# The x chunks of the SSD stage: high and low part of the input streamed side by side under one standing weight

## The chip, the core and the metric

The kernel runs on one core of a Trainium2 chip. The metric is the time of one execution on the device in microseconds (us); three runs of the kernel before gave 2785.11 to 2786.41 us, median 2785.78 us. A core has a matrix engine (PE, with PEld for its weight loads), a vector engine (DVE), a scalar engine (ACT), GpSimd (POOL) and a queue engine for transfers (SP). Each works through its own list of instructions in order and waits at semaphores.

## What is computed

One inference step of two identical layers on 128 context and 128 latent tokens (256 in all), width 2048. Each layer normalises and modulates its input, multiplies it by one wide input projection, and feeds two branches: windowed attention, and a bidirectional Mamba-2 scan (SSD) over 64 heads in 8 groups. The change concerns the SSD input `xs`, 4096 of the columns of the projection:

```
h = rmsnorm(x, norm_g) * (1 + scale) + shift
q, k, v, z_a, xbc, z_s, dt_f, dt_b, g_a, g_s = split_cols(h @ w_in, IN_SPLITS)
xbc = silu(centred_conv(xbc, conv_w, conv_b))        # depthwise, 5 taps
xs, b_ssm, c_ssm = split_cols(xbc, (SSD_WIDTH, BC_WIDTH, BC_WIDTH))
```

All is in 32-bit floats. A product of 32-bit accuracy is made of three products of rounded operands: weight and input are split into a high and a low part, and PE adds w_high*h_high, w_high*h_low and w_low*h_high.

## The kernel before, in words

**Halves and chunks.** Each projection is cut into chunks of 512 columns, and a chunk into eight "halves" (a tile of 128 x 1024 words, two blocks of 128 weight rows with 512 columns). SP loads a half into `raw`, ACT rounds it into `w_h` (the high copy, L445), DVE subtracts to make `w_l` (the low part, L450), and PE multiplies. `w_h` and `w_l` are rings of four, so ACT can be at most four halves ahead of PE (`w_used`).

**Two forms of chunk.** In a "tok" chunk the input stands in the array and the 512 weight columns stream past (L472, L473, L484): 12 matmuls of 512 columns per half. In a "ch" chunk (L477, L478, L488) the weights stand, 128 columns at a time, and the 256 tokens stream past: 16 matmuls with `w_h` (each block once with `hT_h`, once with `hT_l`) and 8 with `w_l`, 24 of 256 columns. All three products add up in one place, four blocks of 128 x 256 in two banks of PSUM.

**The SSD stage** is a loop over eight bodies, g = 0 to 7, each with 16 halves: first the x chunk of group g ("ch", banks `PM[0:2]`), then its z chunk ("tok", banks `PM[2:4]`). Between the halves every engine has a table of steps: after half i it does the entries at i. From body 1 on these do the scan of the group before, q = g-1. The entries that matter below:

- ACT: the decay factors, four exponentials per body (L1267) with their clamps (L1259); the third and fourth (steps 8 and 10) wait until PE has used the tile they overwrite (y_part). `conv` (L1313, step 11) reads the finished x chunk, applies the middle tap and the bias and writes `X`; `silu` (L1320, step 15); `squares` (L1288, after it), the sums for the norm, which wait for DVE's `add_y`. Then comes the high copy of the next body's first half.
- DVE: `M` (three L1502, steps 5, 7, 9, 11), the other four taps of the convolution (L1546, steps 12 and 13), the end of y for group q (`add_y`, three L1502, step 15), `y_lo` (L1768, step 8).
- PE: `y_start` (L750, step 0), `y_diag` (L750, steps 5, 7, 9, 11), `final_states` (L750, step 14, into banks `A[2:4]`).
- POOL: two multiplications for y and for the states (L2051, L2057) after DVE's last `M`.

In body 0 there is no scan yet; there PE forms the C-B products of the eight groups (`cb`, steps 4 to 11, in the four banks of `A` in turn), and DVE and ACT copy them out. After body 7 the PS stage goes on with chunks of the "tok" form and carries the steps of q = 7.

Of the kernel before, what the change touches and what calls it, by code (L numbers as in the profile page):

```python
# [20 lines left out]
P = 128  # L21
# [240 lines left out]
def build(nc, a, o):  # L262
    with ExitStack() as ctx:
# [183 lines left out]
        def lo_half(dve, c, i, n=N):  # L447
# [282 lines left out]
        def _(pe):  # L730
# [30 lines left out]
            def layer(L, more):  # L761
# [105 lines left out]
                def cb(q):  # L867

                    if q == 0:
                        pe.wait_ge(s_("conv_silu"), L * 12 + 3)  # L870
                        pe.wait_ge(s_("H_ready"), L + 1)
                        pe.wait_ge(s_("tail_ready"), L + 1)
                    if q == 4:
                        pe.wait_ge(s_("conv_silu"), L * 12 + 4)
                    if q >= 4:
                        pe.wait_ge(s_(("cb_even", "cb_odd")[q % 2]), L * 4 + (q - 4) // 2 + 1)
                    for s in range(2):
                        fp32(A[:, q % 4, s * P:(s + 1) * P], BC[:, q, s * P:(s + 1) * P], BC[:, NG + q, s * P:(s + 1) * P], s == 0)
# [58 lines left out]
                def ssd_steps(q):  # L937
# [6 lines left out]
                    st[7] = st[7] + [lambda: banks_back(q)]  # L944
                    return st

                def ssd_body(g, steps):
                    halves(base + PH_SSD + g * 2, "ch", 0, ub + U_SSD + g, hT_h, hT_l, steps)
# [141 lines left out]
        def _(act):  # L1090
# [38 lines left out]
            def layer(L, more):  # L1129
# [103 lines left out]
                def cb_odd(q):  # L1233

                    act.wait_ge(s_("cb_done"), L * NG + q + 1)
                    act.activation(BC[:, q, :], A[:, q % 4, 0:256], F.Copy)
                    act.activation(Bt(q), A[:, q % 4, 256:384], F.Copy).then_inc(s_("cb_odd"), 1)

                def z_silu(q):
                    chunk_done(act, base + PH_SSD + q * 2 + 1)  # L1240
# [51 lines left out]
                def ssd_steps(q):  # L1292
# [10 lines left out]
                        st[7].append(lambda: y_hi(q - 1))  # L1303
                    return st

                def conv(g):
                    chunk_done(act, base + PH_SSD + g * 2)
                    act.wait_ge(s_("chw_ready"), L + 1)
                    act.wait_ge(s_("conv_silu"), L * 12 + 4 + g)
                    if g:  # L1310
                        act.wait_ge(s_("xt_T"), L * NG + g)
                    for t in range(4):
                        mm = act.activation(xc[:, t * 256:(t + 1) * 256].rearrange("p (s n) -> p s n", s=2),  # L1313
                                            psum_sub(pair(0), t), F.Identity,
                                            bias=taps(5, 4 * g + t), scale=taps(2, 4 * g + t))
                    mm.then_inc(s_("conv_center"), 1)

# [16 lines left out]
                ssd_body(0, {0: [decays], 3: [lambda: center(3)], 5: [lambda: bc_silu(3), lambda: end_phase(act)], 8: [lambda: cb_odd(1)], 9: [lambda: fetch(0), lambda: fetch(1)], 10: [lambda: cb_odd(3)],  # L1334
                             12: [lambda: cb_odd(5)], 14: [lambda: cb_odd(7)]})
# [151 lines left out]
        def _(dve):  # L1487
# [42 lines left out]

            tap_done = {}

            def conv_taps(banks, tile, freed, which=(0, 1, 3, 4)):

                at = []
                for t in range(4):
                    acc = xc[:, t * 256:(t + 1) * 256].rearrange("p (s n) -> p s n", s=2)
                    at.append((acc, psum_sub(banks, t)))
# [32 lines left out]
            def layer(L, more):  # L1571
# [27 lines left out]

                def h_lo(q):  # L1600
                    dve.wait_ge(s_("hT_hi"), L * 4 + q + 1)
                    hs = hT_h[:, 4 * q:4 * q + 4].rearrange("p k n -> p (k n)")
                    tt(hT_l[:, 4 * q:4 * q + 4].rearrange("p k n -> p (k n)"), h32[q], hs.bitcast(F32), ALU.subtract)\
                        .then_inc(s_("hT_ready"), 1)

                def dt_abs():
# [33 lines left out]
                def conv_bc(k, half):  # L1640

                    par, use = ((1, 0), (0, 0), (0, 1), (1, 1))[k]
                    if half == 0:
                        dve.wait_ge(s_("conv_center"), L * 12 + k + 1)
                    conv_taps(bc_banks(k), 32 + 4 * k, bank_free[par], ((0, 1), (3, 4))[half])
# [127 lines left out]
                def ssd_steps(q):  # L1773
# [24 lines left out]
                ssd_body(0, {2: [decay_dt], 4: [lambda: conv_bc(3, 0), lambda: conv_bc(3, 1)], 5: [lambda: end_phase(dve)], 7: [lambda: cb_even(0)], 9: [lambda: cb_even(2)],  # L1798
                             11: [lambda: cb_even(4)], 14: [lambda: cb_even(6)]})
# [365 lines left out]
```

## Time and profile before

| | |
|---|---|
| median of three runs | 2785.78 us |
| profiled execution, own time | 2784.14 us |
| its span, first to last instruction | 2782.3 us |
| busy: PE, DVE, ACT, POOL | 98%, 71%, 53%, 6% of the span |
| SSD stage of layer 0, from 230 to 663 us | PE busy 432.74 of 433.00 us |
| one body (start of one y_start to the next) | 53.71 us |

The profile is of one execution. Its own time lies 1.84 us beyond the span and 1.64 us below the median of the runs. The share of busy time says which engine is full; which engine sets the time is read where waits end, so the rows below follow one body engine by engine.

### The profile page before, as it was taken

How to read it: one execution, taken by the hardware profiler on the slowest of the kernel's cores; microseconds unless marked ns; L12 is line 12 of the kernel's file. 1: busy time of each engine (PE TensorE's matmuls, PEld its weight loads, DVE VectorE, ACT ScalarE, POOL GpSimd, SP SyncE). 2: the span in 40 equal slices, each digit the busy share in tenths (PEclk: the TensorE clock that was granted, in tenths of full speed). 3: DMA queues.
4: the chain of work that ended last, by engine and by line, in shares of the span. 5: the costliest groups of instructions: out<-in, count | busy, mean ns of one | idle time of the engine just before them, and what ended most of it. 6: DMA issues, size and time to landing. Idle time of an engine off the chain costs nothing.

```text
span 2782.3 us, 39471 instructions
## 1 busy us (share of the span) xinstructions
PE 2716.4 (98%) x15824; PEld 2325.3 (84%) x15824; DVE 1966.6 (71%) x2288; ACT 1482.8 (53%) x2145; POOL 172.5 (6%) x242
## 2 busy tenths in 40 slices
PE   7999999999999999999999999999999999999997
PEld 4798898888887888877779898889888888987886
DVE  2487788887997455599976788888866644545554
ACT  3356877785333455534334577687744444445443
POOL 0000101101000000000010010110110000000000
PEclk9999999999999999999999999999999999999999
DMA  9956666666887644678985666666566664545664
GB/s 394 340 184 203 218 226 209 203 224 237 317 303 260 200 143 160 198 278 295 334 298 168 204 215 222 200 221 226 190 223 239 242 202 155 179 154 182 201 216 165
DMA packets 175671, 627.91 MB, mean 226 GB/s; under 512 B 21028, under 2 KB 23332, under 8 KB 175104
## 3 DMA queue, kind: packets, MB, share of 16 engines
q1 hardware_dynamic: 155376, 558.24, 58.0%
q0 software_dynamic: 10672, 33.30, 4.2%
q10 hardware_dynamic: 9440, 33.84, 3.8%
q8 instruction: 125, 2.05, 0.3%
q14 instruction: 58, 0.48, 0.1%
HBM read 611.37 MB, written 13.93 MB: 225 GB/s over the span
## 4 chain that ended last, share of the span: by engine, by line
PE 79%; DVE 13%; issue 3%; DMA 3%; ACT 1%; SPq 0%; DVEq 0%; POOLq 0%; POOL 0%; ACTq 0%
PE PM L472 16%; PE PM L484 16%; PE PM L473 15%; PE PM L488 7%; PE PM L477 7%; PE PM L478 7%; PE A L750 6%; DVE arena L532 4%; DVE w_l L450 3%; DVE Zt L532 2%; DMA Zt<-in_w_mod 2%; DVE X L1546 1%; DVE X L532 1%; PE PM L747 1%; PE A L747 1%
## 5 line engine op out<-in xcount | busy, mean ns | idle before, releaser
L450 DVE TENSOR_TENSOR w_l<-raw,w_h 128x1024 fp32r<-128x1024 f32 (+1 forms) x880 | 1060.9, 1223 | 686.2 <-ACT w_h L445 679.3
L445 ACT ACTIVATE w_h<-raw 128x1024 fp32r<-128x1024 f32 (+1 forms) x880 | 906.5, 1047 | 802.6 <-PE PM L484 543.0
L472 PE MATMUL PM<-w_h,hT_h 128*128 128x512 f32 x1408 | 563.3, 400 | 2.1 <-issue 1.9
L473 PE MATMUL PM<-w_h,hT_l 128*128 128x512 f32 x1408 | 549.2, 390 | 0.0
L477 PE MATMUL PM<-hT_h,w_h 128*128 128x256 f32 x1920 | 479.3, 287 | 4.8 <-ACT w_h L445 2.6
L478 PE MATMUL PM<-hT_l,w_h 128*128 128x256 f32 x1920 | 470.3, 283 | 0.0
L472 PE MATMUL PM<-w_h,Z 128*128 128x512 f32 x1024 | 401.9, 392 | 3.9 <-DVE arena L1502 2.8
L473 PE MATMUL PM<-w_h,Z 128*128 128x512 f32 x1024 | 398.8, 389 | 0.0
L484 PE MATMUL PM<-w_l,hT_h 128*128 128x512 f32 x1408 | 377.7, 390 | 3.0 <-DVE w_l L450 3.0
L477 PEld LDWEIGHTS PM<-hT_h,w_h 128*128 128x128 f32 x1920 | 367.2, 191 | 12.9 <-issue 7.2
L478 PEld LDWEIGHTS PM<-hT_l,w_h 128*128 128x128 f32 x1920 | 367.8, 192 | 2.1 <-issue 1.4
L484 PEld LDWEIGHTS PM<-w_l,hT_h 128*128 128x128 f32 x1408 | 263.9, 188 | 61.2 <-DVE w_l L450 4.9
L472 PEld LDWEIGHTS PM<-w_h,hT_h 128*128 128x128 f32 x1408 | 264.6, 188 | 59.8 <-issue 7.8
L473 PEld LDWEIGHTS PM<-w_h,hT_l 128*128 128x128 f32 x1408 | 264.6, 188 | 55.8 <-issue 3.3
L484 PE MATMUL PM<-w_l,Z 128*128 128x512 f32 x1024 | 275.4, 391 | 5.6 <-DVE w_l L450 5.5
L488 PE MATMUL PM<-hT_h,w_l 128*128 128x256 f32 x1920 | 270.0, 283 | 4.4 <-DVE w_l L450 4.4
L488 PEld LDWEIGHTS PM<-hT_h,w_l 128*128 128x128 f32 x1920 | 247.5, 192 | 5.6 <-DVE w_l L450 5.6
L472 PEld LDWEIGHTS PM<-w_h,Z 128*128 128x128 f32 x1024 | 192.2, 188 | 49.3 <-issue 5.4
L484 PEld LDWEIGHTS PM<-w_l,Z 128*128 128x128 f32 x1024 | 190.9, 188 | 50.3 <-DVE w_l L450 10.7
L473 PEld LDWEIGHTS PM<-w_h,Z 128*128 128x128 f32 x1024 | 192.3, 188 | 39.9 <-issue 0.5
L1259 ACT ACTIVATE Zt<-Zt,SA 128x128 f32<-128x128 f32 x512 | 162.6, 391 | 1.6 <-DMA Zt<-acs_scratch 1.6
L1502 DVE TENSOR_TENSOR arena<-arena 128x512 f32<-128x512 f32 (+2 forms) x158 | 142.4, 901 | 5.4
(198 smaller groups left out, 2216.8 us busy)
## 6 DMA issues: line engine op xcount, KB each, us to landing
raw<-in_w_in SPq DMA_DIRECT2D x608, 512.0 KB, 4.4
raw<-in_w_ps SPq DMA_DIRECT2D x128, 512.0 KB, 4.6
Zt<-in_w_mod SPq DMA_DIRECT2D x96, 512.0 KB, 13.2
arena<-in_w_mod SPq DMA_DIRECT2D x80, 512.0 KB, 6.5
Zt<-acs_scratch ACTq DMA_DIRECT2D x64, 512.0 KB, 4.8
raw<-in_w_pa SPq DMA_DIRECT2D x64, 512.0 KB, 3.9
raw<-in_w_out SPq DMA_DIRECT2D x64, 512.0 KB, 5.5
arena<-in_states POOLq DMA_DIRECT2D x16, 512.0 KB, 7.3
```

The costliest lines, as they stand in the source:

```text
L445: act.activation(w_h[:, k % RING, :, 0:n], half_raw(k, n), ACT.Copy).then_inc(hi_ready, 1)
L450: dve.tensor_tensor(w_l[:, k % RING, :, 0:n], half_raw(k, n), w_h[:, k % RING, :, 0:n].bitcast(F32), ALU.subtract).then_inc(lo_ready, 1)
L472: pe.matmul(tok_out(s), hi[:, kt, tk], wh, start=kt == 0, stop=False, skip_group_check=True)
L473: pe.matmul(tok_out(s), lo[:, kt, tk], wh, start=False, stop=False, skip_group_check=True)
L477: pe.matmul(ch_out(t), wh[:, cs], hi[:, kt], start=kt == 0 and t % 2 == 0, stop=False, skip_group_check=True)
L478: pe.matmul(ch_out(t), wh[:, cs], lo[:, kt], start=False, stop=False, skip_group_check=True)
L484: mm = pe.matmul(tok_out(s), hi[:, kt, s * TOK:(s + 1) * TOK], wl, start=False, stop=kt == last_kt, skip_group_check=True)
L488: mm = pe.matmul(ch_out(t), wl[:, t * P:(t + 1) * P], hi[:, kt], start=False, stop=kt == last_kt, skip_group_check=True)
L532: ins = dve.scalar_tensor_tensor(out=acc, in0=held, scalar=c, in1=acc, op0=ALU.mult, op1=ALU.add)
L750: return pe.matmul(out, lhsT, rhs, start=start, stop=stop, skip_group_check=True)
L1259: ins = act.activation(rows_of[:, ds], rows_of[:, ds], F.Relu, scale=-1.0, bias=SA[:, ds, q * HG + h:q * HG + h + 1])
L1502: return dve.tensor_tensor(out, a_, b_, op)
```

## The change

The x chunks get their own form of half. The weights are laid out anew on the host: a half now holds four blocks of 128 weight rows with 256 columns each, and the x chunk of a group is worked as two sub-chunks of 256 columns, halves 0 to 3 and 4 to 7. `hT_h` and `hT_l` become two sides of one tile `hT`, so that a standing block of `w_h` meets high and low part of the input in one matmul of 512 columns. The low sums stand in their own half of a bank: the two sub-chunks fill four banks, `PM[0:2]` and `A[2:4]`, and after each sub-chunk ACT copies its low sums to `X` (`x_low`) and DVE adds them to the high ones in PSUM (`x_sum`). `conv` waits for both sums and moves from step 11 to step 12 of ACT; `x_low` stands at steps 8 and 11, `x_sum` at 10 and 11. Since `A[2:4]` is now taken, the `cb` products use two banks instead of four, in pairs at steps 4, 7, 10 and 13, `final_states` waits until the convolution has read `A[2:4]` (`bank_free0`), and the second sub-chunk waits until the states of two bodies before have left it (`st_stored`).

```diff
+    x_columns = w_in[:, :, C_XBC:C_BC].reshape(DEPTH, 4, 4, P, NG, 2, N // 2).transpose(0, 4, 5, 1, 3, 2, 6)
+    given["w_in"][:, B_XBC:B_BC] = x_columns.reshape(DEPTH, NG, 8, P, 2 * N)
...
-        hT_h = sb("hT_h", [P, KT, 256], F32R)
-        hT_l = sb("hT_l", [P, KT, 256], F32R)
+        hT = sb("hT", [P, KT, 512], F32R)
+        hT_h, hT_l = hT[:, :, 0:256], hT[:, :, 256:512]
...
+        def mm_x(pe, c, i):
+            k = K(c, i)
+            banks = x_sub_banks(i // 4)
...
+            pe.wait_ge(hi_ready, k + 1)
+            for kk in range(4):
+                kt = i % 4 * 4 + kk
+                for t in range(2):
+                    pe.matmul(banks[:, t, :], wh[:, kk, t * P:(t + 1) * P], hT[:, kt, :], start=kt == 0, stop=False, skip_group_check=True)
+            pe.wait_ge(lo_ready, k + 1)
+            for kk in range(4):
+                kt = i % 4 * 4 + kk
+                for t in range(2):
+                    mm = pe.matmul(banks[:, t, 0:256], wl[:, kk, t * P:(t + 1) * P], hT_h[:, kt], start=False, stop=kt == KT - 1,
+                                   skip_group_check=True)
+            mm.then_inc(w_used, 1)
...
+        def x_sub_banks(sub):
+            return (pair(0), A[:, 2:4, :])[sub]
...
                 def final_states(q):
                     if q:
                         pe.wait_ge(s_("st_stored"), L * NG + q)
+                    if q < NG - 1:
+                        pe.wait_ge(bank_free[0], ub + U_SSD + q + 3)
...
+                def x_chunk(g, steps):
+                    c = base + PH_SSD + g * 2
+                    bank_wait(pe, 0, ub + U_SSD + g)
+                    for i in range(8):
...
+                        if i == 4 and g > 1:
+                            pe.wait_ge(s_("st_stored"), L * NG + g - 1)
+                        mm_x(pe, c, i)
...
-                ssd_body(0, {4 + q: [lambda q=q: cb(q)] for q in range(NG)})
+                ssd_body(0, {4 + 3 * i: [lambda i=i: cb(2 * i), lambda i=i: cb(2 * i + 1)] for i in range(NG // 2)})
...
+                def x_low(g, sub):
+                    act.wait_ge(w_used, K(base + PH_SSD + g * 2, 4 * sub + 3) + 1)
...
+                    act.activation(xc[:, sub * 512:(sub + 1) * 512].rearrange("p (b n) -> p b n", b=2),
+                                   x_sub_banks(sub)[:, :, 256:512], F.Copy).then_inc(s_("x_low"), 1)
...
                 def conv(g):
-                    chunk_done(act, base + PH_SSD + g * 2)
+                    act.wait_ge(s_("x_summed"), (L * NG + g) * 2 + 2)
...
-                    st[11] = [lambda: conv(g)] + st.get(11, [])
+                    st[8] = st.get(8, []) + [lambda: x_low(g, 0)]
+                    st[11] = [lambda: x_low(g, 1)] + st.get(11, [])
+                    st[12] = [lambda: conv(g)] + st.get(12, [])
...
+                def x_sum(g, sub):
+                    dve.wait_ge(s_("x_low"), (L * NG + g) * 2 + sub + 1)
+                    hi_part = x_sub_banks(sub)[:, :, 0:256]
+                    low_part = xc[:, sub * 512:(sub + 1) * 512].rearrange("p (b n) -> p b n", b=2)
+                    tt(hi_part, hi_part, low_part, ALU.add).then_inc(s_("x_summed"), 1)
...
-                    st[12] = [lambda: conv_1(g)]
-                    st[13] = [lambda: conv_2(g)]
+                    st[10] = st.get(10, []) + [lambda: x_sum(g, 0)]
+                    st[11] = [lambda: x_sum(g, 1)] + st.get(11, [])
+                    st[12] = [lambda: conv_1(g)] + st.get(12, [])
+                    st[13] = [lambda: conv_2(g)] + st.get(13, [])
```

DVE in a body with a scan, from the low parts of halves 10 and 11 to the first taps, before (L450 is the low part, L1502 on `arena` the three instructions of `M`, L1546 a tap):

```order
L450 TENSOR_TENSOR w_l<-raw,w_h 128x1024 [waits hi_ready] x2
L1502 TENSOR_TENSOR arena<-arena,SA 128x1024 [waits exp_done]
L1502 TENSOR_TENSOR arena<-arena 128x1024 [waits dve_chain]
L1502 TENSOR_TENSOR arena<-arena 128x2x256 [waits dve_chain]
L450 TENSOR_TENSOR w_l<-raw,w_h 128x1024 [waits hi_ready]
L1546 SCALAR_TENSOR_TENSOR X<-PM,chw,X 128x2x126 [waits conv_center]
```

The same place in the changed kernel, whose lines are L452, L1559 and L1603:

```order
L452 TENSOR_TENSOR w_l<-raw,w_h 128x1024 [waits hi_ready]
L1559 TENSOR_TENSOR PM<-PM,X 128x2x256 [waits x_low]
L452 TENSOR_TENSOR w_l<-raw,w_h 128x1024 [waits hi_ready]
L1559 TENSOR_TENSOR A<-A,X 128x2x256 [waits x_low]
L1559 TENSOR_TENSOR arena<-arena,SA 128x1024 [waits exp_done]
L1559 TENSOR_TENSOR arena<-arena 128x1024 [waits dve_chain]
L1559 TENSOR_TENSOR arena<-arena 128x2x256 [waits dve_chain]
L452 TENSOR_TENSOR w_l<-raw,w_h 128x1024 [waits hi_ready]
L1603 SCALAR_TENSOR_TENSOR X<-PM,chw,X 128x2x126 [waits conv_center]
```

The two sums stand ahead of the last `M`; what follows them on DVE keeps its order.

ACT in the same body, at step 8, before (L445 is the high copy of halves 8 and 9, L1267 the third exponential, L1259 a clamp):

```order
L445 ACTIVATE w_h<-raw 128x1024 [waits w_used,raw_loaded1]
L1267 ACTIVATE arena<-Zt 128x1024 [waits act_chain,y_part]
L1259 ACTIVATE Zt<-Zt,SA 128x128 [waits decays_loaded1]
L1259 ACTIVATE Zt<-Zt,SA 128x128 x3
L445 ACTIVATE w_h<-raw 128x1024 [waits w_used,raw_loaded2]
```

And in the changed kernel (L447, L1313, L1305; the copy of the low sums is L1358):

```order
L447 ACTIVATE w_h<-raw 128x1024 [waits w_used,raw_loaded1]
L1313 ACTIVATE arena<-Zt 128x1024 [waits act_chain,y_part]
L1305 ACTIVATE Zt<-Zt,SA 128x128 [waits decays_loaded1]
L1305 ACTIVATE Zt<-Zt,SA 128x128 x3
L1358 ACTIVATE X<-PM 128x512 [waits xt_T,conv_silu,w_used]
L447 ACTIVATE w_h<-raw 128x1024 [waits w_used,raw_loaded2]
```

The copy of the first low sums stands between the clamps and the high copy of half 9.

ACT at steps 10 to 13 of the changed kernel, with the second copy and the convolution's first pass (L1368), which stood in the place of the second copy before:

```order
L1313 ACTIVATE arena<-Zt 128x1024 [waits act_chain,y_part]
L447 ACTIVATE w_h<-raw 128x1024 [waits w_used,raw_loaded4]
L1358 ACTIVATE X<-A 128x512 [waits xt_T,conv_silu,w_used]
L1241 DMA Zt<-acs_scratch 128x1024 [waits exp_done]
L447 ACTIVATE w_h<-raw 128x1024 [waits w_used,raw_loaded0]
L1368 ACTIVATE X<-PM,chw 128x256 [waits conv_silu,xt_T,chw_ready,x_summed]
L1368 ACTIVATE X<-PM,chw 128x256
L1368 ACTIVATE X<-A,chw 128x256 x2
L447 ACTIVATE w_h<-raw 128x1024 [waits w_used,raw_loaded1]
```

`conv` now comes one high copy later and waits for DVE's second sum.

## Rows read from the trace of the kernel before

**Rows 1.** Busy time by stretch: span from:to us, busy us (instructions) per engine.

```profile
230.00:663.00 433.00, 432.74 (x2670) 380.42 (x2670) 361.46 (x446) 322.93 (x562) 56.23 (x63) 1.00 0.64 211
```

**Rows 2.** Timeline of PE, body 5, layer 0: start us, us, instruction, count, [idle before].

```profile
452.13 0.28 PE L477 MATMUL PM<-hT_h,w_h 128*128 128x256 f32 x1
...
455.01 0.28 PE L477 MATMUL PM<-hT_h,w_h 128*128 128x256 f32 x1
...
474.81 0.39 PE L472 MATMUL PM<-w_h,hT_h 128*128 128x512 f32 x1
...
477.54 1.00 PE L750 MATMUL A<-X,arena 128*128 128x64 f32 x8
```

**Rows 3.** Chain of waits, in order of time: PE's y_start of two bodies (start us, us).

```profile
446.83 1.72 PE A L750 x4
...
500.54 1.72 PE A L750 x4
```

**Rows 4.** Timeline of ACT in the body of rows 2.

```profile
451.78 1.04 ACT L445 ACTIVATE w_h<-raw 128x1024 fp32r<-128x1024 f32 x1
...
463.70 1.05 ACT L445 ACTIVATE w_h<-raw 128x1024 fp32r<-128x1024 f32 x1
465.55 1.06 ACT L1267 ACTIVATE arena<-Zt 128x1024 f32<-128x1024 f32 x1 [0.80 <-PE A L750]
...
467.68 1.05 ACT L445 ACTIVATE w_h<-raw 128x1024 fp32r<-128x1024 f32 x1
```

**Rows 5.** The same body: busy time of ACT from squares to the high copy of half 8.

```profile
439.78:464.75 24.97, 24.85 (x48) 1.00 0.70 238
```

**Rows 6.** Timeline of DVE, the same engine order, in a body of layer 1.

```profile
1821.04 1.22 DVE L450 TENSOR_TENSOR w_l<-raw,w_h 128x1024 fp32r<-128x1024 f32 x1 [2.60 <-ACT w_h L445]
...
1836.45 1.22 DVE L450 TENSOR_TENSOR w_l<-raw,w_h 128x1024 fp32r<-128x1024 f32 x1
...
1850.35 1.98 DVE L450 TENSOR_TENSOR w_l<-raw,w_h 128x1024 fp32r<-128x1024 f32 x1
```

**Rows 7.** Timeline of ACT at the ends of that body, and a wait in the one before.

```profile
1774.10 1.29 ACT L1259 ACTIVATE Zt<-Zt,SA 128x128 f32<-128x128 f32 x4 [1.34 <-DMA Zt<-acs_scratch]
...
1807.96 0.63 ACT L1288 ACTIVATE arena<-X 128x512 f32<-128x512 f32 x1 [4.50 <-DVE X L1502]
...
1861.09 0.63 ACT L1288 ACTIVATE arena<-X 128x512 f32<-128x512 f32 x1 [4.50 <-DVE X L1502]
```

**Rows 8.** Groups by line and shape: busy us, mean ns of one, idle before.

```profile
L1393 ACT ACTIVATE arena<-PM 128x512 f32<-128x512 f32 x8 | 4.6, 578 | 0.0
L1502 DVE TENSOR_TENSOR arena<-A,SA 128x512 f32<-128x512 f32 x32 | 20.5, 683 | 0.0
L1281 ACT ACTIVATE arena<-A 128x1024 f32<-128x1024 f32 x16 | 16.1, 1007 | 0.0
L1502 DVE TENSOR_TENSOR X<-X,A 128x1024 f32<-128x1024 f32 x16 | 19.4, 1215 | 0.0
L1502 DVE TENSOR_TENSOR arena<-arena,cst 128x256 f32<-128x256 f32 x32 | 12.1, 419 | 0.0
```

**Rows 9.** Timeline of POOL in the body of rows 6.

```profile
1849.20 2.04 POOL L2057 TENSOR_TENSOR arena<-X,SA 128x512 f32<-128x512 f32 x2
```

**Rows 10.** Timeline of DVE in the body of rows 2: the last eight taps.

```profile
484.64 3.19 DVE L1546 SCALAR_TENSOR_TENSOR X<-PM,chw,X 128x254 f32<-128x254 f32 x8
```

**Rows 11.** Timeline of ACT in body 1, layer 0, and at the PS stage's start.

```profile
250.72 1.06 ACT L1267 ACTIVATE arena<-Zt 128x1024 f32<-128x1024 f32 x1 [2.58 <-PE A L750]
...
280.33 2.96 ACT L445 ACTIVATE w_h<-raw 128x1024 fp32r<-128x1024 f32 x3
...
602.79 2.96 ACT L445 ACTIVATE w_h<-raw 128x1024 fp32r<-128x1024 f32 x3 [0.17 <-issue]
```

**Rows 12.** Timeline of PE: body 2's first half, and the PS stage's first.

```profile
282.68 0.28 PE L477 MATMUL PM<-hT_h,w_h 128*128 128x256 f32 x1
...
605.34 0.47 PE L472 MATMUL PM<-w_h,hT_h 128*128 128x512 f32 x1 [0.26 <-issue]
```

More of the change, by code:

```diff
@@ L451, in lo_half @@
                               w_h[:, k % RING, :, 0:n].bitcast(F32), ALU.subtract).then_inc(lo_ready, 1)
+        def mm_x(pe, c, i):
+            k = K(c, i)
+            banks = x_sub_banks(i // 4)
+            wh = w_h[:, k % RING].rearrange("p t n -> p (t n)").rearrange("p (t n) -> p t n", t=4)
+            wl = w_l[:, k % RING].rearrange("p t n -> p (t n)").rearrange("p (t n) -> p t n", t=4)
+            pe.wait_ge(hi_ready, k + 1)
[10 more added lines that the diff above has]
+            mm.then_inc(w_used, 1)
         def mm_half(pe, c, i, kind, banks, hi, lo, last=7):
@@ L627, in psum_sub, with x_sub @@
             return banks[:, t // 2, (t % 2) * 256:(t % 2 + 1) * 256].rearrange("p (s n) -> p s n", s=2)
+        def x_sub_banks(sub):
+            return (pair(0), A[:, 2:4, :])[sub]
+        def x_sub(t):
+            return x_sub_banks(t // 2)[:, t % 2, 0:256].rearrange("p (s n) -> p s n", s=2)
         def x_banks(q):
@@ L874, in cb @@
                         pe.wait_ge(s_("conv_silu"), L * 12 + 4)
-                    if q >= 4:
-                        pe.wait_ge(s_(("cb_even", "cb_odd")[q % 2]), L * 4 + (q - 4) // 2 + 1)
+                    if q >= 2:
+                        pe.wait_ge(s_(("cb_even", "cb_odd")[q % 2]), L * 4 + (q - 2) // 2 + 1)
                     for s in range(2):
-                        fp32(A[:, q % 4, s * P:(s + 1) * P], BC[:, q, s * P:(s + 1) * P], BC[:, NG + q, s * P:(s + 1) * P], s == 0)
-                    transpose(A[:, q % 4, 256:384], BC[:, q, 0:P]).then_inc(s_("cb_done"), 1)
+                        fp32(A[:, q % 2, s * P:(s + 1) * P], BC[:, q, s * P:(s + 1) * P], BC[:, NG + q, s * P:(s + 1) * P], s == 0)
+                    transpose(A[:, q % 2, 256:384], BC[:, q, 0:P]).then_inc(s_("cb_done"), 1)
                 def y_start(q):
@@ L945, in ssd_steps @@
                     return st
+                def x_chunk(g, steps):
+                    c = base + PH_SSD + g * 2
+                    bank_wait(pe, 0, ub + U_SSD + g)
+                    for i in range(8):
+                        if i == 4 and g == 0:
+                            pe.wait_ge(s_("conv_silu"), L * 12 + 3)
+                            pe.wait_ge(s_("tail_ready"), L + 1)
+                        if i == 4 and g > 1:
+                            pe.wait_ge(s_("st_stored"), L * NG + g - 1)
+                        mm_x(pe, c, i)
+                        for step in steps.get(i, ()):
+                            step()
                 def ssd_body(g, steps):
-                    halves(base + PH_SSD + g * 2, "ch", 0, ub + U_SSD + g, hT_h, hT_l, steps)
+                    x_chunk(g, steps)
                     halves(base + PH_SSD + g * 2 + 1, "tok", 1, ub + U_SSD + g, hT_h, hT_l, steps, first=8)
-                ssd_body(0, {4 + q: [lambda q=q: cb(q)] for q in range(NG)})
+                ssd_body(0, {4 + 3 * i: [lambda i=i: cb(2 * i), lambda i=i: cb(2 * i + 1)] for i in range(NG // 2)})
                 for g in range(1, NG):
@@ L1235, in cb_odd @@
                     act.wait_ge(s_("cb_done"), L * NG + q + 1)
-                    act.activation(BC[:, q, :], A[:, q % 4, 0:256], F.Copy)
-                    act.activation(Bt(q), A[:, q % 4, 256:384], F.Copy).then_inc(s_("cb_odd"), 1)
+                    act.activation(BC[:, q, :], A[:, q % 2, 0:256], F.Copy)
+                    act.activation(Bt(q), A[:, q % 2, 256:384], F.Copy).then_inc(s_("cb_odd"), 1)
                 def z_silu(q):
@@ L1304, in ssd_steps @@
                     return st
+                def x_low(g, sub):
+                    act.wait_ge(w_used, K(base + PH_SSD + g * 2, 4 * sub + 3) + 1)
+                    act.wait_ge(s_("conv_silu"), L * 12 + 4 + g)
+                    if g:
+                        act.wait_ge(s_("xt_T"), L * NG + g)
+                    act.activation(xc[:, sub * 512:(sub + 1) * 512].rearrange("p (b n) -> p b n", b=2),
+                                   x_sub_banks(sub)[:, :, 256:512], F.Copy).then_inc(s_("x_low"), 1)
                 def conv(g):
-                    chunk_done(act, base + PH_SSD + g * 2)
+                    act.wait_ge(s_("x_summed"), (L * NG + g) * 2 + 2)
                     act.wait_ge(s_("chw_ready"), L + 1)
@@ L1313, in conv @@
                         mm = act.activation(xc[:, t * 256:(t + 1) * 256].rearrange("p (s n) -> p s n", s=2),
-                                            psum_sub(pair(0), t), F.Identity,
+                                            x_sub(t), F.Identity,
                                             bias=taps(5, 4 * g + t), scale=taps(2, 4 * g + t))
@@ L1333, in ssd_body @@
                     ch.reset()
[L1334 to L1335 removed]
+                ssd_body(0, {0: [decays], 3: [lambda: center(3)], 5: [lambda: bc_silu(3), lambda: end_phase(act)], 8: [lambda: cb_odd(1)], 9: [lambda: fetch(0), lambda: fetch(1)], 11: [lambda: cb_odd(3)],
+                             13: [lambda: cb_odd(5)], 15: [lambda: cb_odd(7)]})
                 for g in range(1, NG):
@@ L1531, in _, with conv_taps @@
             tap_done = {}
-            def conv_taps(banks, tile, freed, which=(0, 1, 3, 4)):
+            def conv_taps(sub, tile, freed, which=(0, 1, 3, 4)):
                 at = []
@@ L1537, in conv_taps @@
                     acc = xc[:, t * 256:(t + 1) * 256].rearrange("p (s n) -> p s n", s=2)
-                    at.append((acc, psum_sub(banks, t)))
+                    at.append((acc, sub(t)))
                 for j in which:
@@ L1601, in h_lo @@
                     dve.wait_ge(s_("hT_hi"), L * 4 + q + 1)
-                    hs = hT_h[:, 4 * q:4 * q + 4].rearrange("p k n -> p (k n)")
-                    tt(hT_l[:, 4 * q:4 * q + 4].rearrange("p k n -> p (k n)"), h32[q], hs.bitcast(F32), ALU.subtract)\
+                    hs = hT_h[:, 4 * q:4 * q + 4]
+                    tt(hT_l[:, 4 * q:4 * q + 4], h32[q].rearrange("p (k n) -> p k n", k=4), hs.bitcast(F32), ALU.subtract)\
                         .then_inc(s_("hT_ready"), 1)
@@ L1644, in conv_bc @@
                         dve.wait_ge(s_("conv_center"), L * 12 + k + 1)
-                    conv_taps(bc_banks(k), 32 + 4 * k, bank_free[par], ((0, 1), (3, 4))[half])
+                    conv_taps(lambda t: psum_sub(bc_banks(k), t), 32 + 4 * k, bank_free[par], ((0, 1), (3, 4))[half])
                     if half:
@@ L1708, in cb_even @@
                     dve.wait_ge(s_("cb_done"), L * NG + q + 1)
-                    dve.tensor_copy(BC[:, q, :], A[:, q % 4, 0:256])
-                    dve.tensor_copy(Bt(q), A[:, q % 4, 256:384]).then_inc(s_("cb_even"), 1)
+                    dve.tensor_copy(BC[:, q, :], A[:, q % 2, 0:256])
+                    dve.tensor_copy(Bt(q), A[:, q % 2, 256:384]).then_inc(s_("cb_even"), 1)
                 def masked(q):
@@ L1780, in ssd_steps @@
                     return st
+                def x_sum(g, sub):
[3 more added lines that the diff above has]
+                    tt(hi_part, hi_part, low_part, ALU.add).then_inc(s_("x_summed"), 1)
                 def conv_1(g):
                     dve.wait_ge(s_("conv_center"), L * 12 + 4 + g + 1)
-                    conv_taps(pair(0), 4 * g, bank_free[0], (0, 1))
+                    conv_taps(x_sub, 4 * g, bank_free[0], (0, 1))
                 def conv_2(g):
-                    conv_taps(pair(0), 4 * g, bank_free[0], (3, 4))
+                    conv_taps(x_sub, 4 * g, bank_free[0], (3, 4))
                     dve.wait_ge(bank_free[0], ub + U_SSD + g + 2)
@@ L1797, in ssd_body @@
                     ch.reset()
-                ssd_body(0, {2: [decay_dt], 4: [lambda: conv_bc(3, 0), lambda: conv_bc(3, 1)], 5: [lambda: end_phase(dve)], 7: [lambda: cb_even(0)], 9: [lambda: cb_even(2)],
-                             11: [lambda: cb_even(4)], 14: [lambda: cb_even(6)]})
+                ssd_body(0, {2: [decay_dt], 4: [lambda: conv_bc(3, 0), lambda: conv_bc(3, 1)], 5: [lambda: end_phase(dve)], 7: [lambda: cb_even(0)], 10: [lambda: cb_even(2)],
+                             13: [lambda: cb_even(4)], 15: [lambda: cb_even(6)]})
                 for g in range(1, NG):
```

2 lines of the change are left out of this document (1 added, 1 removed).

## The prediction, made before the changed kernel was run

> **What bounds the kernel now.** I read the busy times by stretch first. In the SSD stage PE is busy for 432.74 of 433.00 us [rows 1], and one body takes 53.71 us from y_start to y_start [rows 3], so PE seems to be the whole story. Then I read the timelines of the other engines, because a full PE does not say how far behind it the next bound lies. It lies close. From `squares` to the high copy of half 8, ACT is busy for 24.85 of 24.97 us [rows 5]; then it waits 0.80 us for PE at the third exponential [rows 4]. DVE takes over from there and works through its list to `add_y`, which releases the next `squares`. So squares, ACT, DVE, squares is a ring of its own. How long it takes without PE is seen in layer 1: ACT lost 1.34 us to a transfer in one body, came late against PE, and ran the next body from squares to squares in 1861.09 - 1807.96 = 53.13 us [rows 7]. PE's 53.71 hides this ring with only 0.58 us to spare.
>
> The ring has three parts [rows 6, 7]. Squares to the low part of half 4 on DVE: 1821.04 - 1807.96 = 13.08. From there to the low part of half 9: 15.41 on DVE. From there to squares: 24.64, all DVE. Beside the middle part runs ACT from the end of the high copy of half 4 (452.82) to that of half 9 (468.73): 15.91, or 15.11 without its wait for PE [rows 4].
>
> **PE's part.** A half of 24 matmuls of 256 columns takes 455.01 - 452.13 = 2.88 us, 0.120 each; one of 12 matmuls of 512 columns takes 477.54 - 474.81 = 2.73 us, 0.2275 each [rows 2]. The new half has 8 of 512 (w_high with both parts side by side) and 8 of 256: 1.82 + 0.96 = 2.78. That saves 0.10 per half, 0.80 per body, and 128 x 0.10 = 12.8 us in the 128 x halves of both layers, if PE alone counts. PE's own body becomes 52.91 us.
>
> The rule of the Trainium skill's page "TensorE: Matmul & The Clock Gate", section "Back-to-back issue gap", speaks against this part: it gives N / 2.4 + 2.5 ns for a matmul of N columns, so 109 for 256 and 216 for 512. By it two short ones cost hardly more than a long one, and the saving would be an estimated 8 x 128 x 2.6 ns = 2.7 us. The trace has 120 and 227.5 ns, so here it decides for 12.8.
>
> **The added work.** Per body ACT does two copies of 128 x 512 out of PSUM, DVE two sums of 128 x 512. The nearest rows: 0.58 us for such a copy and 0.68 for such a sum with one operand in PSUM [rows 8]. Neighbours overlap: three high copies of 1.04 to 1.05 take 2.96 together [rows 4, 11], so some 0.10 is hidden. I take 0.48 per copy and, rounding up since each sum has a wait, 0.60 per sum. No row shows a sum that DVE writes back into PSUM. As bounds I take, for the sum, the rows for half and double the elements, 0.42 and 1.22; for the copy half its own row, 0.29, and the row of 128 x 1024, 1.01 [rows 8], each again less 0.10 (the 0.29 as it is).
>
> Where they stand matters. The first copy stands on ACT between the third exponential's clamps and the high copy of half 9: the ACT branch of the middle part becomes 15.11 + 0.48 = 15.59, longer than DVE's 15.41. The second copy comes after the high copy of half 11; DVE needs it only after the low part of that half, which is longer, so it costs nothing. Both sums stand in the last part, where DVE has no gap: 24.64 + 1.20. `conv` on ACT now waits for the second sum, but DVE has the last `M` and a low part to do before it needs the result, so this wait is covered. The ring becomes 13.08 + 15.59 + 24.64 + 1.20 = 54.51 us. That is 0.80 above the body of today and 1.60 above PE's new 52.91: **the bound moves from PE to the ring of ACT and DVE**, and PE waits at the high copy of each body's first half.
>
> POOL's share: the low part of half 13 takes 1.98 instead of 1.22 us while POOL multiplies [rows 6, 9]. The Trainium skill's page "SBUF — State Buffer", section "SBUF: two separate sides", says that a DVE instruction with two inputs in SBUF and a GpSimd instruction that reads SBUF exclude each other for a whole instruction; the trace agrees, with 0.76 us. POOL starts on the last `M`, and what follows that `M` on DVE keeps its order, so I leave the 0.76 in the ring.
>
> **New waits of PE.** `final_states` waits for the last taps. Before, these end at 484.64 + 3.19 = 487.83 [rows 10]; PE reaches it after y_diag (about 0.8), five more halves of 2.73 and another y_diag from 477.54 on, at 492.8 [rows 2]. The 5 us shrink by 1.2 for the sums and 0.8 for PE. The low part of half 14, next after the taps, ends at about 489.2 and is wanted at 491.9; of these 2.7 some 0.7 are left. Behind both waits stands only PE work that would wait at the next body anyhow. `cb` in pairs costs PE the same products; the copies that free its two banks are due a step or two earlier than the next pair. `hT` as one tile changes the stride of one copy and one subtraction per layer quarter: nothing.
>
> **The sum, layer 0.** Body 0 has no scan, ACT and DVE have time, PE gains 0.80. In body 1 ACT waits 2.58 us for PE at the third exponential [rows 11]; PE comes 0.80 + 6 x 0.10 = 1.40 earlier, the copy adds 0.48, the sums 1.20: squares comes 0.28 later than before. The high copy for body 2 ends at 280.33 + 1.04 + 0.28 = 281.65, while PE would be ready at 282.68 - 1.60 = 281.08 [rows 11, 12]: the ring has taken over. Six bodies, 2 to 7, at +0.80 each bring the PS stage's first high copy to 602.79 + 1.04 + 0.28 + 4.80 = 608.91; PE began there at 605.34 [rows 11, 12]. So the stage ends 3.6 us later. The PS stage has no x work; ACT runs well ahead again there, and PE takes the delay along. Two layers: 7.1 us. The waits for transfers on ACT, which PE did not feel before [rows 7], now count in full; for the one of 1.34 seen I add 0.9. Total +8. Against the profiled execution's own 2784.14 us that is 2792.1; the median of the runs lies 1.64 higher, so I forecast 2794.
>
> By the low bounds (0.29, 2 x 0.32) the ring is 53.77 and the high copy at the PS stage ends at 603.7, 1.6 before PE's old time: 3.2 less in all, 2782.5. By the high ones (0.91, 2 x 1.12) it is 55.98, 13.9 more per layer: 2813.5.
>
> **Rivals.**
> 1. PE keeps the bound and the whole saving comes in: 2785.8 - 12.8 = 2773. For it speaks a PE that never waits [rows 1]. Against it: the added work would have to cost the ring nothing at all, with ACT and DVE without a gap [rows 5]. 13%.
> 2. The added work is nearly hidden: the costs lie at the low bounds, or the 0.76 at half 13 vanishes since the low part now falls clear of POOL. The latter gives a ring of 53.75, squares 0.48 earlier in body 1, and -1.7 per layer: 2782. Against it: the order after the last `M` is unchanged. 22% for something between 2780 and 2790.
> 3. The sum in place is dear: written back to PSUM it costs like twice the elements, 1.12. The ring is 55.55, +1.84 per body; 10.9 per layer: 2807.5. It decides from about 0.85 us per sum. 11%.
> 4. The forecast, 2790 to 2801: 54%.
>
> Of 0.2%, 5.6 us either way, a measurement of this kernel can tell no more than no change. Faster: rival 1 and little else, 14%. Same: rival 2 and the low edge of the forecast, 27%. Slower: 59%. The range 2781 to 2806 leaves out rival 1 and half of rival 3. The forecast's own range is 2790 to 2801.
>
> **What would show it.** Right: in bodies 2 to 7 y_start stands 54.3 to 54.8 us apart; PE idles 1 to 2 us per body before its first matmul with the high copy as releaser; the wait of ACT for PE at the third exponential is gone; an x half on PE takes 2.78; the sums take 0.65 to 0.70. Wrong: bodies of 53 us or less, or a PE still busy throughout. If the sums measure 1.2, rival 3 holds; if the low part of half 13 takes 1.22, rival 2.

## The result, and the profile after

The changed kernel takes 2791.14 us (median of 20 runs, 2788.93 to 2794.03), the kernel before beside it 2784.78 us (20 runs, 2782.83 to 2787.02): a ratio of 1.0022 with a 95% interval of 1.0016 to 1.0029. It is slower, by 6.4 us (4.5 to 8.1 by the interval); the forecast was 2794. The profiled execution took 2788.93 us, its span is 2787.1 us, against 2784.14 and 2782.3 before: 4.8 us more. It is the fastest of the 20 runs.

The busy times of the same stretch as in [rows 1] (from:to, us; busy us and instructions of PE, PEld, DVE, ACT, POOL; clock; DMA share; GB/s), kernel after:

```profile
230.00:663.00 433.00, 425.94 (x2207) 353.50 (x2206) 368.56 (x459) 326.73 (x573) 56.13 (x63) 1.00 0.62 210
```

PE has lost its full house: 7.06 us of 433.00 are idle, where 0.26 were before. The clock is unchanged. Where the idle time lies is told by PE's waits in that stretch (who waited <- for whom: us in total, times, longest):

```profile
PE PM L466 <- ACT w_h L447: 5.8, 6, 1.1
PE PM L494 <- ACT w_h L447: 1.3, 1, 1.3
```

Once per body, at the first x half (L466), and once where the PS stage begins. PE's timeline of the body that answers to [rows 2, 3] (start us, us, instruction, count, [idle before <- releaser]), kernel after:

```profile
444.15 2.08 PE L466 MATMUL PM<-hT,w_h 128*128 128x512 f32 x8 [1.07 <-ACT w_h L447]
446.07 1.11 PE L471 MATMUL PM<-hT,w_l 128*128 128x256 f32 x8
447.02 1.88 PE L780 MATMUL A<-arena 128*128 128x512 f32 x4
...
498.51 2.08 PE L466 MATMUL PM<-hT,w_h 128*128 128x512 f32 x8 [1.06 <-ACT w_h L447]
...
501.39 1.88 PE L780 MATMUL A<-arena 128*128 128x512 f32 x4
```

From y_start to y_start (L780): 501.39 - 447.02 = 54.37 us, against 53.71. A wait of 1.06 to 1.07 stands before each body from the third on, one of 0.44 before body 2. What PE waits for is seen on ACT, kernel after, the places of [rows 4, 5, 7]:

```profile
441.29 0.63 ACT L1334 ACTIVATE arena<-X 128x512 f32<-128x512 f32 x1 [4.50 <-DVE X L1559]
...
442.95 2.95 ACT L447 ACTIVATE w_h<-raw 128x1024 fp32r<-128x1024 f32 x3
...
453.29 1.04 ACT L447 ACTIVATE w_h<-raw 128x1024 fp32r<-128x1024 f32 x1
...
465.20 1.05 ACT L447 ACTIVATE w_h<-raw 128x1024 fp32r<-128x1024 f32 x1
466.15 1.05 ACT L1313 ACTIVATE arena<-Zt 128x1024 f32<-128x1024 f32 x1
...
468.27 0.58 ACT L1358 ACTIVATE X<-PM 128x512 f32<-128x512 f32 x1
468.75 1.05 ACT L447 ACTIVATE w_h<-raw 128x1024 fp32r<-128x1024 f32 x1
...
495.66 0.63 ACT L1334 ACTIVATE arena<-X 128x512 f32<-128x512 f32 x1 [4.50 <-DVE X L1559]
```

`squares` (L1334) waits 4.50 us for DVE's `add_y`, and behind it in ACT's list stands the high copy for which PE waits. The third exponential (466.15) no longer waits for PE: ACT goes from the high copy into it without a gap. Squares to squares is 495.66 - 441.29 = 54.37, the period of PE. On DVE, the place of [rows 6], kernel after:

```profile
454.36 1.23 DVE L452 TENSOR_TENSOR w_l<-raw,w_h 128x1024 fp32r<-128x1024 f32 x1 [2.60 <-ACT w_h L447]
...
469.83 1.23 DVE L452 TENSOR_TENSOR w_l<-raw,w_h 128x1024 fp32r<-128x1024 f32 x1
...
475.23 0.69 DVE L1559 TENSOR_TENSOR PM<-PM,X 128x512 f32<-128x512 f32 x1
475.83 1.21 DVE L452 TENSOR_TENSOR w_l<-raw,w_h 128x1024 fp32r<-128x1024 f32 x1
476.96 0.69 DVE L1559 TENSOR_TENSOR A<-A,X 128x512 f32<-128x512 f32 x1
477.56 1.21 DVE L1559 TENSOR_TENSOR arena<-arena,SA 128x1024 f32<-128x1024 f32 x1
...
484.93 1.96 DVE L452 TENSOR_TENSOR w_l<-raw,w_h 128x1024 fp32r<-128x1024 f32 x1
...
494.40 1.23 DVE L1559 TENSOR_TENSOR X<-X 128x1024 f32<-128x1024 f32 x1
```

No row after that of 454.36 carries a bracket: DVE works without a gap to the end of `add_y`, which releases squares at 495.66. The sums (L1559 on `PM` and `A`) start 0.60 ahead of the next instruction. The low part of half 13 takes 1.96, as before [rows 6].

The chain of waits shows the same ring. Kernel after, shares by engine (before: PE 79%, DVE 13%, ACT 1%), then pieces in order of time (start us, us, what):

```profile
PE 65%; DVE 23%; ACT 5%; issue 4%; DMA 2%; SPq 0%; DVEq 0%; ACTq 0%; POOLq 0%; POOL 0%
```

```profile
441.29 0.73 ACT arena L1334 x2
...
453.38 0.96 ACT w_h L447
454.36 1.23 DVE w_l L452
...
475.31 0.61 DVE PM L1559
...
494.40 1.24 DVE X L1559
495.66 0.73 ACT arena L1334 x2
```

The chain goes round ACT and DVE for the whole body and PE does not appear in it.

### The profile page after: what moved, and what is told of

Read it like the earlier page. It is cut to its first block, busy times and chain, and to the rows that moved or that the text cites. A ratio compares the mean times of both kernels' runs of the same rounds, so it can differ in the third digit from the quotient of the medians.

```text
span 2787.1 us, 37535 instructions
## 1 busy us (share of the span) xinstructions
PE 2708.8 (97%) x14800; PEld 2270.8 (81%) x14800; DVE 1984.7 (71%) x2320; ACT 1496.7 (54%) x2177; POOL 172.0 (6%) x242
## 4 chain that ended last, share of the span: by engine, by line
PE 65%; DVE 23%; ACT 5%; issue 4%; DMA 2%; SPq 0%; DVEq 0%; ACTq 0%; POOLq 0%; POOL 0%
PE PM L494 15%; PE PM L506 15%; PE PM L495 14%; DVE w_l L452 7%; DVE arena L1559 5%; DVE X L1603 4%; PE A L780 3%; PE PM L510 3%; PE PM L499 3%; PE PM L500 3%; DVE arena L554 2%; DVE Zt L554 2%; ACT w_h L447 2%; PE PM L466 2%; PE A L466 2%
## 5 line engine op out<-in xcount | busy, mean ns | idle before, releaser
L452 DVE TENSOR_TENSOR w_l<-raw,w_h 128x1024 fp32r<-128x1024 f32 (+1 forms) x880 | 1060.2, 1222 | 668.8 <-ACT w_h L447 662.2
L447 ACT ACTIVATE w_h<-raw 128x1024 fp32r<-128x1024 f32 (+1 forms) x880 | 905.9, 1046 | 771.1 <-PE PM L506 520.8
L494 PE MATMUL PM<-w_h,hT 128*128 128x512 f32 x1408 | 562.9, 400 | 4.4 <-ACT w_h L447 2.9
L495 PE MATMUL PM<-w_h,hT 128*128 128x512 f32 x1408 | 549.1, 390 | 0.0
L506 PE MATMUL PM<-w_l,hT 128*128 128x512 f32 x1408 | 377.6, 390 | 3.0 <-DVE w_l L452 3.0
L494 PEld LDWEIGHTS PM<-w_h,hT 128*128 128x128 f32 x1408 | 264.6, 188 | 62.2 <-issue 10.1
L506 PEld LDWEIGHTS PM<-w_l,hT 128*128 128x128 f32 x1408 | 263.9, 188 | 60.9 <-DVE w_l L452 4.7
L495 PEld LDWEIGHTS PM<-w_h,hT 128*128 128x128 f32 x1408 | 264.6, 188 | 55.8 <-issue 3.3
L499 PE MATMUL PM<-hT,w_h 128*128 128x256 f32 x896 | 225.7, 289 | 4.3 <-ACT w_h L447 2.6
L500 PE MATMUL PM<-hT,w_h 128*128 128x256 f32 x896 | 220.3, 283 | 0.0
L499 PEld LDWEIGHTS PM<-hT,w_h 128*128 128x128 f32 x896 | 172.2, 192 | 11.9 <-issue 6.7
L500 PEld LDWEIGHTS PM<-hT,w_h 128*128 128x128 f32 x896 | 172.4, 192 | 1.5 <-issue 1.4
L1305 ACT ACTIVATE Zt<-Zt,SA 128x128 f32<-128x128 f32 x512 | 162.4, 391 | 0.0
L1559 DVE TENSOR_TENSOR arena<-arena 128x512 f32<-128x512 f32 (+2 forms) x158 | 142.4, 901 | 5.4
L466 PE MATMUL PM<-hT,w_h 128*128 128x512 f32 x512 | 130.3, 396 | 12.1 <-ACT w_h L447 11.6
L466 PE MATMUL A<-hT,w_h 128*128 128x512 f32 x512 | 130.6, 397 | 0.0
```

The costliest lines, as they stand in the source:

```text
L447: act.activation(w_h[:, k % RING, :, 0:n], half_raw(k, n), ACT.Copy).then_inc(hi_ready, 1)
L466: pe.matmul(banks[:, t, :], wh[:, kk, t * P:(t + 1) * P], hT[:, kt, :], start=kt == 0, stop=False, skip_group_check=True)
L494: pe.matmul(tok_out(s), hi[:, kt, tk], wh, start=kt == 0, stop=False, skip_group_check=True)
L495: pe.matmul(tok_out(s), lo[:, kt, tk], wh, start=False, stop=False, skip_group_check=True)
L499: pe.matmul(ch_out(t), wh[:, cs], hi[:, kt], start=kt == 0 and t % 2 == 0, stop=False, skip_group_check=True)
L500: pe.matmul(ch_out(t), wh[:, cs], lo[:, kt], start=False, stop=False, skip_group_check=True)
```

## The experiments

All are variants of the changed kernel, but for one. The body period is the median of squares to squares in bodies 2 to 7 of the profiled execution; intervals are those of the ratio to the kernel before.

| run | body period, us | time, us | ratio (95%) |
|---|---|---|---|
| after | 54.37 | 2791.14 | 1.0022 (1.0016 to 1.0029) |
| e1: no sums | 53.20 | 2774.34 | 0.9966 (0.9953 to 0.9978) |
| e5: sums twice | 55.57 | 2808.76 | 1.0084 (1.0070 to 1.0098) |
| e2: no copies | 54.33 | 2790.17 | 1.0020 (1.0011 to 1.0029) |
| e3: squares later | 53.03 | 2773.10 | 0.9959 (0.9946 to 0.9971) |
| e6: squares half as late | 53.36 | 2776.79 | 0.9971 (0.9960 to 0.9983) |
| e4: before, squares later | 53.71 | 2783.47 | 0.9998 (0.9989 to 1.0007) |

**Are the sums on the path?** The first run takes DVE's two sums away, the other doubles them.

```diff
-  tt(hi_part, hi_part, low_part, ALU.add).then_inc(s_("x_summed"), 1)
+  dve.sem_inc(s_("x_summed"), 1)
```

> The changed kernel without the two sums of DVE per body (the low sums are copied but not added, so a product is left out); all waits stay. Theory (the ring of ACT and DVE sets the body): the ring falls by the two sums, 54.37 - 1.21 = 53.16 us, just above PE's own 52.91; of PE's saving all but 0.9 us per layer comes in: about 11 us below the kernel before, 2774. Rival (PE is held by its own new waits for banks, or the new half is no faster): no change against the changed kernel, 2791.

```diff
+  spare = x_sub_banks(sub)[:, :, 256:512]
+  tt(spare, spare, low_part, ALU.add)
   tt(hi_part, hi_part, low_part, ALU.add).then_inc(s_("x_summed"), 1)
```

> The changed kernel with a second add on DVE of the same kind behind each of the two sums of a chunk, written where nothing reads it; the output is unchanged. Theory (the ring of ACT and DVE sets the period, and DVE's sums stand in it whole): two more adds at about 0.60 after one another are 1.21 us per body, so squares to squares goes from 54.37 to 55.58 us, and with some seven such bodies in each of two layers the time rises by 17 us over the changed kernel, to about 2808 us. Rival (the sums lie partly beside waits of DVE, and only the first stands on the path): a body of 54.4 to 54.8 us and a time of 2791 to 2797 us.

Without the sums 2774.34, with two of them more 2808.76: 16.8 below and 17.6 above the changed kernel. The body answers step by step: -1.17 and +1.20 us for 2 x 0.60. ACT's timeline with the sums doubled shows the period as 446.00 - 390.44 = 55.56:

```profile
390.44 0.63 ACT L1334 ACTIVATE arena<-X 128x512 f32<-128x512 f32 x1 [4.51 <-DVE X L1559]
...
446.00 0.63 ACT L1334 ACTIVATE arena<-X 128x512 f32<-128x512 f32 x1 [4.50 <-DVE X L1559]
```

So the sums stand in the ring whole, from both sides. Little else in the change costs time: without them the new form is 10 us faster than the kernel before. But the ring is the longer of the two even then: squares to squares takes 53.20, PE alone 53.03 (shown below), so the ring would have kept a little of the saving even if the added work had cost nothing.

In the profiled execution with the sums doubled two of the twelve bodies, of 56.01 and 56.23 us instead of 55.56, have a wait of ACT for a transfer. That of the second:

```profile
1847.26 1.28 ACT L1305 ACTIVATE Zt<-Zt,SA 128x128 f32<-128x128 f32 x4 [0.56 <-DMA Zt<-acs_scratch]
```

In this form such a wait is no longer hidden behind PE, as the prediction said.

**Are the copies?** ACT's two copies are left out, and DVE adds what `X` held.

```diff
-  act.activation(xc[:, sub * 512:(sub + 1) * 512].rearrange("p (b n) -> p b n", b=2),
-                 x_sub_banks(sub)[:, :, 256:512], F.Copy).then_inc(s_("x_low"), 1)
+  act.sem_inc(s_("x_low"), 1)
```

> The changed kernel without ACT's two copies of the low sums per body (DVE adds what X held before). Theory: only the first copy stands in the ring, and there it sticks out of DVE's branch by 0.2 us: the ring is 54.2 us, body 1 gains 0.5; about 3 us below the changed kernel, 2788. Rival (the copies cost the ring their whole duration, 2 x 0.5 us per body): 53.4 us per body and 12 us less, 2779.

The rival fell, but so did a part of the theory: the time is 1.0 us below the changed kernel's, too little to tell from no change (two bodies of this profiled execution, of 55.05 and 55.10, have a wait for a transfer), and the body 54.33 instead of 54.37. The copies cost 0.04 per body, not 0.18. ACT's timeline without copies (body 3, start us, us) shows why:

```profile
346.03 1.05 ACT L447 ACTIVATE w_h<-raw 128x1024 fp32r<-128x1024 f32 x1
...
357.94 1.06 ACT L447 ACTIVATE w_h<-raw 128x1024 fp32r<-128x1024 f32 x1
358.89 1.06 ACT L1313 ACTIVATE arena<-Zt 128x1024 f32<-128x1024 f32 x1
...
361.01 1.06 ACT L447 ACTIVATE w_h<-raw 128x1024 fp32r<-128x1024 f32 x1
```

From the end of half 4's copy to the end of half 9's it is 362.07 - 347.08 = 14.99 us, under the 15.42 that DVE takes for the same part in this run, and not the 15.11 that the prediction got by taking the bracket of 0.80 off the trace of before. There the exponential began 0.80 after its predecessor's end; without a wait it begins 0.11 before it (358.89 against 359.00). A wait also costs the overlap of neighbours, which the bracket does not count.

**Is the ring the bound, and can it be opened?** `squares` is moved behind the high copies of halves 0 and 1 of the next body. All work is done; two high copies leave the ring, and PE gets its weights without waiting for `add_y`.

```diff
                     if q:
+                        st[1].append(lambda: squares(q - 1))
...
-                    if g:
-                        st[15].append(lambda: squares(g - 1))
```

> The changed kernel complete, with one step moved: ACT's squares of body g go behind the high copy of half 1 of the next body instead of standing ahead of its half 0. Theory: two high copies (2 x 0.95 us) leave the ring, which becomes 54.37 - 1.90 = 52.47 us, under PE's 52.91: PE is the bound again and keeps its whole saving, about 12 us below the kernel before, 2772 to 2774. Rival (PE itself is slower in the new form, or its new waits bind): 2788 to 2791.

The same move in the kernel before:

> The kernel before with the same move of the squares. Theory: PE is its bound and the ring had slack, so nothing is gained: within 1 us of the kernel before, 2784 to 2786. Rival (the move is worth something by itself): several us faster, 2772 to 2780.

In the changed kernel it is worth 18 us: 2773.10, faster than both kernels. In the kernel before it is worth nothing (0.9998, 0.9989 to 1.0007), since PE, not the ring, set the body there. The changed kernel with the move, busy times of the stretch of [rows 1], then PE's x halves:

```profile
230.00:663.00 433.00, 432.74 (x2248) 361.01 (x2247) 369.97 (x461) 331.20 (x579) 60.37 (x69) 1.00 0.64 215
```

```profile
447.74 2.00 PE L466 MATMUL PM<-hT,w_h 128*128 128x512 f32 x8
449.58 1.11 PE L471 MATMUL PM<-hT,w_l 128*128 128x256 f32 x8
450.53 2.00 PE L466 MATMUL PM<-hT,w_h 128*128 128x512 f32 x8
```

PE is full again, and from body 1 to body 7 of either layer its bodies all take 53.03 or 53.04 us: this is PE's own. A half takes 450.53 - 447.74 = 2.79, of which 8 matmuls of 512 columns take 1.84, 0.230 each, and 8 of 256 take 0.95, 0.119 each. The Trainium skill's page "TensorE: Matmul & The Clock Gate", section "Back-to-back issue gap", gives 216 and 109 ns, for an isolated matmul, and says that a stream of weight loads and matmuls is spaced otherwise, by about 131 ns at 512 columns. No run here shows any of these, and the measurement decides.

**How much has to leave?** Half the move: squares behind the high copy of half 0 alone (`st[0]` in place of `st[1]`).

> The changed kernel complete, with the squares on ACT moved behind the high copy of half 0 of the next body's weights alone, not behind those of halves 0 and 1 (as in e3_squares_late). Theory (body period is the larger of the ring and PE's own work): 0.95 us leave the ring of 54.37, which makes 53.42, still 0.39 over PE's own 53.03; the time is about 2777 us, between e3_squares_late (2773) and the changed kernel (2791), with a wait of some 0.4 us before PE's first half of each body. Rival A (the gain of e3_squares_late comes from the whole order, and half of the move gives nothing): 2790. Rival B (any move off the end of the ring gives all of it): 2773 with a body of 53.03.

Body 53.36 hits the theory (53.42), and the time, 2776.79, agrees with its 2777; both rivals fall. The place of the wait did not come out as expected: none shows before PE's first half, and PE counts as busy for 432.59 of 433.00 us. PE and DVE of this run, near the end of a body:

```profile
487.55 2.36 DVE L452 TENSOR_TENSOR w_l<-raw,w_h 128x1024 fp32r<-128x1024 f32 x2
```

```profile
485.91 1.07 PE L506 MATMUL PM<-w_l,hT 128*128 128x512 f32 x4
488.83 1.20 PE L506 MATMUL PM<-w_l,hT 128*128 128x512 f32 x4
489.87 1.88 PE L780 MATMUL A<-arena 128*128 128x512 f32 x4
```

And the same three rows of PE with the whole move:

```profile
484.51 1.07 PE L506 MATMUL PM<-w_l,hT 128*128 128x512 f32 x4
487.23 1.07 PE L506 MATMUL PM<-w_l,hT 128*128 128x512 f32 x4
488.14 1.88 PE L780 MATMUL A<-arena 128*128 128x512 f32 x4
```

Without a wait these starts are 2.72 and 0.91 apart; with half the move 2.92 and 1.04. The 0.33 us too much are the whole difference of the bodies, 53.36 - 53.03. The low part of half 14 (the first of the two at 487.55) ends at about 488.77, and PE's matmuls with it start at 488.83. So the ring now reaches PE over a low part of DVE, at half 14, where the prediction had seen 0.7 us left. The wait is so short that the modelled ends of the matmuls cover it: it has no bracket, and PE looks full.

The loss is not in every body. PE's y_start in bodies 3, 4, 6 and 7 of layer 0 of this run:

```profile
337.67 1.88 PE L780 MATMUL A<-arena 128*128 128x512 f32 x4
...
390.71 1.88 PE L780 MATMUL A<-arena 128*128 128x512 f32 x4
...
497.11 1.88 PE L780 MATMUL A<-arena 128*128 128x512 f32 x4
...
550.46 1.88 PE L780 MATMUL A<-arena 128*128 128x512 f32 x4
```

Squares to squares is 53.36 from the start, but PE's own period is first 53.04 and only later 53.35: PE comes out of body 0 behind the ring and is held by it once it has caught up. The run without sums shows the same, 53.03 first and 53.20 in the last bodies. So the time of 2776.79 is in part luck: the ring costs PE 2.3 us in the two SSD stages of the profiled executions, compared with the whole move, and not 14 times 0.33. What makes up the rest of the 3.7 us between the medians is not shown.

Where PE waits for the ring in every body, time goes with the body period: from the changed kernel to the doubled sums (2808.76 - 2791.14) / (55.57 - 54.37) = 14.7 us for each us, about the 14 bodies with a scan (7 in each layer). That is what a ring that sets the period must show.

## Why the prediction was right, step by step

**The bound moved, as forecast.** The mechanism held in each of its marks: period 54.37 (forecast 54.3 to 54.8), PE's wait before each body with the high copy as releaser (1.06; the forecast's lower edge was 1), the third exponential without a wait, sums of 0.69 (0.65 to 0.70). The prediction held 5.6 us for the least that can be told from no change; the 6.4 measured are above that, but their interval begins at 4.5. Rival 1, PE keeps the bound and 12.8 us come in, is what the kernel does once the ring is opened, though the agreement in the number (2773.10, forecast 2773) is partly luck, since PE's saving was smaller than forecast. Rival 2 falls with the 1.96 of half 13's low part and with costs near the forecast, 0.48 for the copy (468.75 - 468.27) and 0.60 for the sum; rival 3 falls with the 0.69 of the sums:

```profile
L1559 DVE TENSOR_TENSOR PM<-PM,X 128x512 f32<-128x512 f32 x16 | 11.1, 692 | 0.0
...
L1358 ACT ACTIVATE X<-PM 128x512 f32<-128x512 f32 x16 | 9.4, 586 | 0.0
```

These are groups of the kernel after (busy us, mean ns of one, idle before); the nearest rows of before, with 578 and 683 [rows 8], were the right ones. Writing back to PSUM adds nothing that shows.

**The ring, part by part.** Forecast 13.08 + 15.59 + 25.84 = 54.51. Measured, from the rows of ACT and DVE after: 454.36 - 441.29 = 13.07; 469.83 - 454.36 = 15.47; 495.66 - 469.83 = 25.83; 54.37 in all. The middle part is the one term of the ring mis-sized, by 0.12, for the reason that the run without copies shows.

**PE's part.** Forecast 2.78 per x half and 52.91 per body; measured 2.79 and 53.03. The saving is 0.68 per body, not 0.80: a half before took 2.88 [rows 2], so eight halves at 2.79 give 0.72; where the other 0.04 went was not traced. Over 16 bodies this makes 10.9 us instead of 12.8. The prediction's estimate of 2.7 us by the Trainium skill's formula, which is for an isolated matmul, as said above, is 2.6 without rounding; the 10.9 is far from either.

**Layer 0 to the PS stage.** Forecast: PE starts there 3.6 later; on the profile's clock it is 607.47 - 605.34 = 2.1. But the two executions differ before the change acts: the first x half of the stage starts at 179.59 here and, in the trace of before, 0.73 later:

```profile
180.32 0.36 PE L477 MATMUL PM<-hT_h,w_h 128*128 128x256 f32 x1 [0.26 <-issue]
```

ACT and PE after, the places of [rows 11, 12]:

```profile
248.68 1.06 ACT L1313 ACTIVATE arena<-Zt 128x1024 f32<-128x1024 f32 x1 [2.06 <-PE A L780]
```

```profile
179.59 2.06 PE L466 MATMUL PM<-hT,w_h 128*128 128x512 f32 x8 [0.26 <-issue]
...
281.07 2.06 PE L466 MATMUL PM<-hT,w_h 128*128 128x512 f32 x8 [0.44 <-ACT w_h L447]
...
607.47 0.47 PE L494 MATMUL PM<-w_h,hT 128*128 128x512 f32 x1 [1.29 <-ACT w_h L447]
```

Counted from the first x half, the stage takes 607.47 - 179.59 = 427.88 us against 605.34 - 180.32 = 425.02: 2.86 more, where 3.6 was forecast. In layer 1 it is 428.17 against 425.02, 3.15 more. Together that is 6.0 of the 7.1 forecast, and near the 6.4 between the medians; that the profiled spans lie only 4.8 apart comes from the other stages, which took 1.2 less in this execution.

The account of layer 0 closes. PE reaches the third exponential of body 1 earlier by 250.72 - 248.68 - 0.73 = 1.31 (1.40 forecast), and squares, counted from the first x half, comes 0.25 later (98.60 against 98.35; 0.28 forecast). The six bodies add 326.20 - 322.23 = 3.97 from squares to squares and not 4.80, since the ring is 0.14 shorter than forecast. PE's wait at the PS stage ends 0.15 later than the end of the high copy that the forecast took. The sum is 3.57 - 0.03 - 0.83 + 0.15 = 2.86.

The 0.9 for ACT's waits for transfers was not needed in this profiled execution, whose bodies in layer 1 are all 54.36 to 54.38. That such a wait counts is shown by the runs without copies and with the sums doubled; how often other runs of the changed kernel meet it is not shown. Of the gap between forecast and result, 2794 and 2791.14, the ring's 0.14 explains 12 x 0.14 = 1.7 us.

**The waits that were to cost nothing** did so: `conv` waits 1.76 us for DVE's second sum, off the path, `final_states` shows no wait, and with squares moved by two copies all the new waits are in place and each body takes PE's own 53.03 us. A full PE alone would not show it: without the sums PE is busy for 432.74 of 433.00 us too, while its last bodies take 53.20.

## What to carry to other kernels

A full engine tells how long a body takes, not how near the next bound is: follow the wait that ends last on each of the other engines until it closes on itself, and add up that ring before work is moved onto its engines. Here some 11 us of saved matrix time turned into 6 us lost because 1.2 us per body went onto engines with 0.58 to spare. Where the added work can't be left out, the cure is to open the ring: an instruction that waits long for its input should not stand ahead of what another engine needs.

## What the runs showed that was not expected

- An idle bracket can understate its wait. Taking away ACT's 0.80 us before an exponential gained 0.91 (from 0.80 after its predecessor's end to 0.11 before it), since neighbours on ACT overlap only where none waits. With the sums doubled, waits for a transfer of 0.33 and 0.56 made their bodies 0.45 and 0.67 longer.
- PE can lose 0.33 us in a body, 0.6% of it, with no wait in the profile and 432.59 of 433.00 us busy. The period between two like instructions shows it, the busy share doesn't.
- The period of the ring is not at once that of PE. With half the move squares come 53.36 apart from body 2 on, PE's y_start 53.03 to 53.05 apart in the first bodies and 53.35 only in the last: a bound that lies a little above another costs nothing until the slower start is caught up.
